# Forgetting attention with the 16 meta keys in a block of their own

**Trace summary.** How to read it: one execution, slowest core, us unless ns; L and a number is a source line. 1 busy time by engine, 2 the same in 40 slices (tenths; PEclk the granted TensorE clock), 3 DMA queues, 4 the chain that set the end, 5 groups by cost and what they waited for, 6 DMA issues and landing times.

```text
span 1661.1 us, 27363 instructions
## 1 busy us (share of the span) xinstructions
PE 1638.8 (99%) x9476; PEld 1484.0 (89%) x9476; DVE 1082.1 (65%) x2320; ACT 774.6 (47%) x1630; POOL 346.6 (21%) x503
## 2 busy tenths in 40 slices
PE   8999999999999999999999999999999999999998
PEld 8999999999999989989988998888888888888886
DVE  7566666635999544364445597778887668774744
ACT  6487887865778433342234333222222434343521
POOL 1323333234322322234533120000000000000242
PEclk9999999999999999999999999999999999999999
DMA  5222212322222554563334332344443764444541
GB/s 181 80 62 58 62 48 60 98 81 69 68 68 58 189 164 162 171 218 124 133 127 127 115 108 97 119 145 134 143 145 131 247 208 116 127 152 123 190 165 76
DMA packets 164347, 205.43 MB, mean 124 GB/s; under 512 B 16168, under 2 KB 113256, under 8 KB 164240
## 3 DMA queue, kind: packets, MB, share of 16 engines
q1 hardware_dynamic: 164240, 204.04, 38.3%
HBM read 144.88 MB, written 57.32 MB: 122 GB/s over the span
## 4 chain that ended last, share of the span: by engine, by line
PE 81%; DVE 9%; issue 4%; ACT 3%; POOL 2%; DMA 1%; SPq 0%; DVEq 0%; POOLq 0%; ACTq 0%
PE gb L543 8%; PE gb L2400 5%; PE sc L3283 5%; PE gb L3283 5%; PE gb L2935 4%; PE gb L2771 4%; PE sc L2935 4%; PE tp L2935 4%; PE tp L3283 4%; PE gb L993 3%; PE gb L994 3%; PE gb L995 3%; PE tp L842 3%; PE sc L2559 3%; PE tp L2559 3%
## 5 line engine op out<-in xcount | busy, mean ns | idle before, releaser
L513 POOL TENSOR_TENSOR wl<-raw,wh 128x256 fp32r<-128x256 f32 x168 | 125.1, 776 | 260.7 <-ACT wh L498 173.5
L993 PE MATMUL gb<-Xh,wh 128*128 128x384 f32 (+1 forms) x504 | 173.1, 343 | 0.0
L994 PE MATMUL gb<-Xh,wl 128*128 128x384 f32 (+1 forms) x504 | 170.9, 339 | 0.0
L995 PE MATMUL gb<-Xl,wh 128*128 128x384 f32 (+1 forms) x504 | 170.9, 339 | 0.0
L3407 POOL TENSOR_TENSOR wl<-raw,wh 128x1024 fp32r<-128x1024 f32 x2 | 5.3, 2628 | 559.6 <-ACT wh L3398 559.6
L543 PE MATMUL gb<-Xh,wh 128*128 128x384 f32 (+1 forms) x288 | 104.0, 361 | 0.0
L543 PE MATMUL gb<-Xh,wl 128*128 128x384 f32 (+1 forms) x288 | 97.6, 339 | 0.0
L543 PE MATMUL gb<-Xl,wh 128*128 128x384 f32 (+1 forms) x288 | 97.4, 338 | 0.0
L993 PEld LDWEIGHTS gb<-Xh,wh 128*128 128x128 f32 x504 | 94.9, 188 | 0.4
L994 PEld LDWEIGHTS gb<-Xh,wl 128*128 128x128 f32 x504 | 94.9, 188 | 0.1
L995 PEld LDWEIGHTS gb<-Xl,wh 128*128 128x128 f32 x504 | 94.8, 188 | 0.0
(11 more groups left out here) (569 smaller groups left out, 4764.5 us busy)
## 6 DMA issues: line engine op xcount, KB each, us to landing
zr<-u_scr SPq DMA_DIRECT2D x91, 256.0 KB, 3.0
raw<-in_w_in SPq DMA_DIRECT2D x70, 256.0 KB, 3.3
u_scr<-ustore SPq DMA_DIRECT2D x26, 576.0 KB, 4.5
u_scr<-ustore SPq DMA_DIRECT2D x13, 768.0 KB, 3.2
sig_scr<-sig SPq DMA_DIRECT2D x16, 576.0 KB, 3.1
raw<-in_w_up SPq DMA_DIRECT2D x36, 256.0 KB, 4.5
kc<-in_cache_fox_k SPq DMA_DIRECT2D x8, 1024.0 KB, 5.7
vc<-in_cache_fox_v SPq DMA_DIRECT2D x8, 1024.0 KB, 7.6
```

Source lines behind the costliest of these rows:

```text
L513: last = nc.gpsimd.tensor_tensor(wl[U.slot][:, q], raw[U.slot][:, q], wh[U.slot][:, q].bitcast(F32), ALU.subtract)
L993: nc.tensor.matmul(bank[:, 0:x1 - x0], wh[U.slot][:, ws], Xh3[:, k, x0:x1], start=(k == 0), stop=False)
L994: nc.tensor.matmul(bank[:, 0:x1 - x0], wl[U.slot][:, ws], Xh3[:, k, x0:x1], start=False, stop=False)
L995: last = nc.tensor.matmul(bank[:, 0:x1 - x0], wh[U.slot][:, ws], Xl3[:, k, x0:x1], start=False, stop=(k == KT - 1))
```

**Timings so far.**

- median of 3 runs: 1664.07 us (1662.11 to 1664.15)
- profiled execution, its time / its span: 1662.88 us / 1661.1 us
- TensorE matmul busy: 1638.8 us, 99% of the span
- TensorE weight load busy: 1484.0 us, 89%
- VectorE / ScalarE / GpSimd busy: 1082.1 / 774.6 / 346.6 us
- chain that ended last: TensorE 81%, VectorE 9%, issue 4%, ScalarE 3%, GpSimd 2%, DMA 1%
- granted TensorE clock: 0.999 of full speed

**Task.**

```python
k_all = concatenate([k_meta, k_prompt])            # 16 + 1024 keys
v_all = concatenate([v_meta, v_prompt])
c = cumsum(concatenate([lf_meta, lf_prompt]))
for each block of 128 queries and each head:
    s = q @ k_all.T * 64 ** -0.5
    s = where(key_frame <= query_frame, s + c_q - c_k, -inf)   # meta keys are always seen
    o = softmax(s) @ v_all
# fox_k_p and fox_v_p return k_all and v_all, rows 0..15 the meta tokens
```

**Change tried.** The key blocks become 16 meta keys alone (block 0, columns 0 to 127 turned, of which rows 16 to 127 meet zero weights) and then full blocks of 128 prompt frames from column 16. The low part of the meta probabilities goes to rows 32 to 47 of PTh's block 0, where the weights hold a second copy of the meta values; block 0 then takes one matmul and no PTl. Block 0 of Vs is zeroed once by VectorE ahead of the stage instead of after it, and filled once per pair of heads. GpSimd's clearing of the tails and TensorE's wait for it are gone. The stores of K and V follow the new blocks, and all wait for the third round.

```diff
-KVB = [P * j for j in range(9)] + [KEYS]
+KVB = [0] + [META + P * j for j in range(8)] + [S0]
+LFB = [P * j for j in range(9)] + [KEYS]
...
-        def fox_tail_pool(pool, n):
-            i = n % 8
-            if n >= 2:
-                pool.wait_ge(tp_full, TURN[n - 2][-1] + 1)
-            nc.gpsimd.memset(u[n % 2][:, fox_w(i):P * (i + 2)], 0.0).then_inc(tail_zero, 1)
...
         def fox_turn_pe(pe, n, j):
             if j == 0:
                 pe.wait_ge(p_scaled, n + 1)
-                pe.wait_ge(tail_zero, n + 1)
             a, b = four_by_four(n % 8 + 2)[j]
-            round_fill(pe, Round(TURN[n][j]), [u[n % 2][:, P * m:P * m + P] for m in range(a, b)])
+            round_fill(pe, Round(TURN[n][j]), [u[n % 2][:, KVB[m]:KVB[m] + P] for m in range(a, b)])
...
         def fox_turned_dve(v, n, j):
...
-            nc.vector.tensor_tensor(PTl3[:, a:b, x:x + P], four(rbank[R.slot])[:, 0:b - a, :],
-                                    PTh3[:, a:b, x:x + P].bitcast(F32), ALU.subtract).then_inc(tp_free[R.slot], 1)
+            y = 1 if j == 0 else 0
+            if y:
+                nc.vector.tensor_tensor(PTh3[32:32 + META, 0, x:x + P], rbank[R.slot][0:META, 0:P],
+                                        PTh3[0:META, 0, x:x + P].bitcast(F32), ALU.subtract).then_inc(meta_lo, 1)
+            nc.vector.tensor_tensor(PTl3[:, a + y:b, x:x + P], four(rbank[R.slot])[:, y:b - a, :],
+                                    PTh3[:, a + y:b, x:x + P].bitcast(F32), ALU.subtract).then_inc(tp_free[R.slot], 1)
...
         def fox_values_pe(pe, G):
...
-            for j in range(2 * e + 3):
+            pe.wait_ge(meta_lo, 2 * G + 2)
+            pe.wait_ge(vs_done, 2 * (H // 2) + 2)
+            nc.tensor.matmul(po[:, o:o + 2 * P], Vs4[:, H % 2, 0, :], PTh3[:, 0, :], start=True, stop=False)
+            for j in range(1, 2 * e + 3):
                 x = P if j == 2 * e + 2 else 0
                 vs = Vs4[:, H % 2, j, :]
-                nc.tensor.matmul(po[:, o + x:o + 2 * P], vs, PTh3[:, j, x:2 * P], start=(j == 0), stop=False)
+                nc.tensor.matmul(po[:, o + x:o + 2 * P], vs, PTh3[:, j, x:2 * P], start=False, stop=False)
                 last = nc.tensor.matmul(po[:, o + x:o + 2 * P], vs, PTl3[:, j, x:2 * P], start=False, stop=(j == 2 * e + 2))
...
         def v_round_act(act, p, r):
...
+            y = 1 if r == 0 else 0
+            if y:
+                act.wait_ge(vm_zero, 1)
+                nc.scalar.activation(Vs4[0:META, :, 0:1, 0:DH], heads_of(rbank[R.slot], 0, 1)[0:META], ACT.Copy).then_inc(tp_hi, 1)
+            nc.scalar.activation(Vs4[:, :, 4 * r + y:b, 0:DH], heads_of(rbank[R.slot], y, b - 4 * r), ACT.Copy).then_inc(tp_hi, 1)
...
+        def meta_values_dve(v, R, n):
+            nc.vector.tensor_tensor(Vs4[0:META, :, 0:1, DH:P], heads_of(rbank[R.slot], 0, 1)[0:META],
+                                    Vs4[0:META, :, 0:1, 0:DH].bitcast(F32), ALU.subtract).then_inc(vs_done, 1)
+            v.wait_ge(vs_done, n + 1)
+            nc.vector.tensor_copy(Vs4[32:32 + META, :, 0:1, :], Vs4[0:META, :, 0:1, :]).then_inc(vs_done, 1)
+        def meta_zero_dve(v):
+            nc.vector.memset(Vs4[:, :, 0:1, :].bitcast(F32), 0.0).then_inc(vm_zero, 1)
...
         def kv_store(sp, p, rounds, p_out, s_out):
-            rounds_read(sp, [Round(r) for r in rounds[0:2]])
-            full = part(O[p_out][0:SEQ, :], p, P).rearrange("(j t) n -> t j n", t=P)
...
+            rounds_read(sp, [Round(r) for r in rounds])
+            full = part(O[p_out][META:KEYS, :], p, P).rearrange("(j t) n -> t j n", t=P)
...
```

More of the change, by code:

```diff
@@ L153, in number_rounds @@
             V_ROUND.setdefault(p, []).append(r)
-            hi += 2
+            hi += 3 if t == 2 else 2
             HI[r] = hi
@@ L429, in layer @@
         ckb_in = [sem(f"ckb_in{h}") for h in range(2)]
-        zero_s, one_set, tail_zero = sem("zero_s"), sem("one_set"), sem("tail_zero")
+        zero_s, one_set = sem("zero_s"), sem("one_set")
         q_kept, k_kept, v_kept = sem("q_kept"), sem("k_kept"), sem("v_kept")
@@ L1353, in v_round_act @@
             act.wait_ge(tp_full, R.n + 1)
-            nc.scalar.activation(Vs4[:, :, 4 * r:b, 0:DH], heads_of(rbank[R.slot], 0, b - 4 * r), ACT.Copy).then_inc(tp_hi, 1)
+            y = 1 if r == 0 else 0
[3 more added lines that the diff above has]
+            nc.scalar.activation(Vs4[:, :, 4 * r + y:b, 0:DH], heads_of(rbank[R.slot], y, b - 4 * r), ACT.Copy).then_inc(tp_hi, 1)
             w = P * len(KVB[4 * r:4 * r + 4])
@@ L1361, in v_round_dve @@
             v.wait_ge(tp_hi, HI[R.n])
-            nc.vector.tensor_tensor(Vs4[:, :, 4 * r:b, DH:P], heads_of(rbank[R.slot], 0, b - 4 * r),
-                                    Vs4[:, :, 4 * r:b, 0:DH].bitcast(F32), ALU.subtract).then_inc(tp_free[R.slot], 1)
+            y = 1 if r == 0 else 0
+            if y:
+                meta_values_dve(v, R, 2 * p)
+            nc.vector.tensor_tensor(Vs4[:, :, 4 * r + y:b, DH:P], heads_of(rbank[R.slot], y, b - 4 * r),
+                                    Vs4[:, :, 4 * r + y:b, 0:DH].bitcast(F32), ALU.subtract).then_inc(tp_free[R.slot], 1)
+        def meta_values_dve(v, R, n):
[5 more added lines that the diff above has]
+            nc.vector.memset(Vs4[:, :, 0:1, :].bitcast(F32), 0.0).then_inc(vm_zero, 1)
         def k_round_act(act, p, r):
@@ L1374, in kv_store @@
         def kv_store(sp, p, rounds, p_out, s_out):
-            rounds_read(sp, [Round(r) for r in rounds[0:2]])
-            full = part(O[p_out][0:SEQ, :], p, P).rearrange("(j t) n -> t j n", t=P)
-            sp.dma_start(full, tm[:, 0:SEQ].rearrange("t (j n) -> t j n", j=8)).then_inc(kv_out, 16)
-            rounds_read(sp, [Round(rounds[2])])
-            sp.dma_start(part(O[p_out][SEQ:KEYS, :], p, P), tm[0:META, SEQ:SEQ + P]).then_inc(kv_out, 16)
+            rounds_read(sp, [Round(r) for r in rounds])
+            full = part(O[p_out][META:KEYS, :], p, P).rearrange("(j t) n -> t j n", t=P)
+            sp.dma_start(full, tm[:, P:9 * P].rearrange("t (j n) -> t j n", j=8)).then_inc(kv_out, 16)
+            sp.dma_start(part(O[p_out][0:META, :], p, P), tm[0:META, 0:P]).then_inc(kv_out, 16)
             sp.dma_start(part(O[s_out], p, P), tm[:, 9 * P:10 * P]).then_inc(kv_out, 16)
@@ L1510, in fox_pool @@
                 p, t = divmod(s, 16)
-                if s < ITEMS:
-                    fox_tail_pool(pool, s)
                 if 4 <= s + 2 < ITEMS:
@@ L1581, in pre_round_pe @@
             pe.wait_ge(cst_in, 96)
-            for n, c0 in enumerate(KVB):
+            for n, c0 in enumerate(LFB):
                 last = nc.tensor.transpose(rbank[R.slot][:, 8 * n:8 * n + 8], lfq[:, c0:c0 + P], ident[0:8, 0:8])
@@ L1627, in pre_round_act @@
             if j == 0:
-                act.wait_ge(vm_zero, 1)
                 nc.scalar.activation(Vs4[0:META, :, 0:1, 0:DH], heads_of(rbank[R.slot], 0, 1)[0:META], ACT.Copy).then_inc(tp_hi, 1)
@@ L1639, in pre_dve @@
             v.wait_ge(pv_done, GROUPS)
-            nc.vector.memset(Vs4[:, :, 0:1, :].bitcast(F32), 0.0).then_inc(vm_zero, 1)
             for g in range(2):
@@ L1661, in pre_round_dve @@
             if j == 0:
[L1662 to L1665, removed]
+                meta_values_dve(v, R, 8)
             a, b = (1, 4) if j == 0 else (0, 4) if j == 1 else (0, 1)
@@ L1820, in swa_values_pe @@
             if G == 0:
-                pe.wait_ge(vs_done, 2)
+                pe.wait_ge(vs_done, 10)
                 rounds_read(pe, [Round(SWA_PRE + 1), Round(SWA_PRE + 2)])
-            pe.wait_ge(meta_lo, 2 * G + 2)
+            pe.wait_ge(meta_lo, ITEMS + 2 * G + 2)
             pe.wait_ge(o_done, GROUPS + (G if G == GROUPS - 1 else G - G % 2))
@@ L3732, in _ @@
             k_split_dve(v, 0)
+            meta_zero_dve(v)
             for c in range(3):
```

**After the run.** The edit hardly moved the run time (+0.15%).

| | before | after |
|---|---|---|
| median (lowest to highest), 20 runs each | 1663.83 us (1662.11 to 1665.59) | 1666.61 us (1664.97 to 1669.23) |
| ratio of after to before, 95% interval | | 1.0015 (1.0009 to 1.0021) |
| profiled execution: span | 1661.1 us | 1664.7 us |
| last value matmul of branch A starts | 364.11 us | 364.77 us |

What follows compares the result with a forecast made beforehand. The prediction took TensorE's queue of matmuls to bound branch A (85 to 368 us, TensorE busy 282.71 of 283 us). Only the removed matmuls counted: 1664.1 - 3.8 = 1660.3 us, range 1657.8 to 1662.8.

Steps and rivals of the forecast that it cites:

- What a removed matmul is worth: Branch A's value matmuls: one fewer for each of 32 pairs, each worth 0.12 us between starts, 3.8 us in all.
- What is added lies off the path: Branch A: VectorE's added work, 64 x 0.14 = 9 us, fits in its 108 us of room and costs nothing.
- strongest way to the other side: Branch A: turn banks free 0.14 us later, all met as waits; 9 us back against 3.8, kernel 1669.5 us.
- I expect the saving to arrive at the end whole: Stages behind branch A: as full of TensorE work (99%), so all 3.8 us saved reach the kernel's end.
- Their going brings nothing: GpSimd's clearing of the tails, 64 x 0.19 us: released nobody late, so dropping it saves nothing.
- The store of V: Starts a round later; may hold ScalarE for some tenths of a microsecond, four times.

**Why the prediction was wrong.**

The prediction was 1660.3 us (1657.8 to 1662.8): 3.8 us less, since TensorE never waits in branch A and issues 32 matmuls fewer, each worth 0.12 us. The kernel took 1666.61 us against 1663.83 before, 2.8 us more.

- **What a removed matmul is worth: right.** The prediction took the distance of two starts, 0.12 us, not the listed duration of 0.28 us. The value matmuls of the 32 pairs took 46.2 us by starts before and 42.4 us after: 3.8 us.
- **"What is added lies off the path": wrong, and this is the step that failed.** It was argued from an average: VectorE had 108 us of idle time in 283, and 9 us more should fit. But VectorE is idle where it waits itself, most of all for TensorE's scores (38.5 us) and ScalarE's copies of turned blocks (18.4 us), and what TensorE needs from it (a PSUM bank read out, the low part of the last blocks) was before the change ready just in time at some steps of every pair of heads: in one, VectorE's split ended at 156.18 us and the matmuls that need it started at 156.39. An operation put ahead of such a release delays TensorE. The trace of before held the sign: the weight loads of three turns already waited for VectorE's split, 0.9 us in all, while the matmul column that was read (282.71 of 283 us) covers such gaps. In the kernel after, leaving out the 16x128 subtraction per item brought the end of branch A forward by 2.9 us (364.77 to 361.88). The prediction's strongest way to the other side had this mechanism: each bank free 0.14 us later, all 9 us of it met as waits. (9 against 3.8 make 1669.3 us, not the 1669.5 it wrote.) VectorE's time did grow by about that, 10.0 us with its changed split alone; about a third of the 9 came as waits.
- **What the sum left out.** The change also gives VectorE two operations of 0.28 us per pair of heads on the meta values, eight in all; the prediction gave them no term. They stand ahead of releases in the fifth and sixth step of a pair of heads, and leaving them out too brought another 2.0 us (361.88 to 359.86), nearly as much as the 2.2 us that they take.
- **The main cause**, then: VectorE's added operations, which delay releases that were just in time. Without both kinds branch A ends 4.9 us earlier (364.77 to 359.86 us) and the kernel takes 1661.70 us instead of 1666.61. Against the kernel before with the matmuls alone taken out (361.23 us) the whole change ends branch A 3.5 us later, which is more than the 2.9 us that the matmuls had brought there. Shown from the other side, VectorE's changed split alone, put into the kernel before without any saving, made branch A 2.1 us longer and the kernel 1665.90 us.
- **"I expect the saving to arrive at the end whole": wrong by a quarter in branch A itself.** With the matmuls alone taken out of the kernel before, branch A ended 2.9 us earlier, not 3.8: the shorter queue meets VectorE's releases sooner, and 0.9 us came back as waits. At the end 1.9 us were left (1661.98 us; the interval of the ratio, 0.9982 to 1.0000, just reaches no change).
- **"Their going brings nothing", of GpSimd's clearing of 112 columns per item: right in sum only.** With the clearing put back the kernel took 1666.53 us, as without. But branch A ended 1.35 us later, as a VectorE copy runs into a GpSimd operation that the clearing delays (0.28 to 0.70 us), and 1.1 us were won at 570 us, where without the clearing two GpSimd copies run into two VectorE operations (0.24 to 0.79 us), and TensorE waits 1.54 instead of 0.39 us.
- **The store of V**, which starts a round later and was thought to hold ScalarE for some tenths: no cost is seen. With VectorE's additions left out and this store as after the change, only waits of 0.1 to 0.2 us at the turns of K are left, and the kernel before without the matmuls has as many.

What stays open: the profiled execution was 3.6 us longer, of which 0.66 us had arrived by the end of branch A and 1.1 came at 570 us. The traced execution of before lies 0.95 us below the median of its kernel (1662.88 against 1663.83), so part of the 3.6 can be its own. About 0.8 us arose in the sliding-window stage between, where all traces lose between 0.05 and 1.65 us against the one trace of before, and 0.8 at 727 us, behind a load for which ScalarE waited 1.42 us and which is late in this trace alone. No run isolated these two. Nor is it shown why GpSimd's gap before its copies is 0.53 us in each of the three traces without the clearing and 0.23 us in the four with it.

**What to carry to other kernels.**

Where one engine is full and the others are not, work put on another engine is free only if it stands behind the release that the full engine needs next; look for the steps in which that release comes within a few tenths of a microsecond of its use, since the average idle share does not show them. A shorter queue on the full engine makes these steps tighter by itself, so expect less than the full price of what was removed. An added operation may be better placed behind the one that frees the bank, or on an engine with no release pending; no run here tried that. Count every operation that the change adds, also those done only a few times.

**What the runs showed of the hardware.**

- VectorE's price of a small operation: 16x128 took 280 ns, as long as 128x128 (283 ns on average), both reading PSUM. Cutting 128 columns off the large one won 126 ns (median 682 to 556). Splitting an operation so costs more than it moves.
- VectorE and GpSimd delay one another when their operations overlap: a VectorE copy of 16x256 took 0.28 us alone and 0.70 beside a GpSimd operation on SBUF data, GpSimd copies of 64x64 took 0.23 us alone and 0.52 and 0.79 us beside VectorE operations that ended just before they did. The Trainium skill, "SBUF — State Buffer", section "SBUF: two separate sides", says that the two share a pair of ports as an exclusive lock, where the VectorE operation runs in a two-port mode or has two inputs in SBUF (then only against a GpSimd operation that reads SBUF): whoever starts first holds it for the whole instruction. These rows agree: the operation that started second is the long one, and it ends 0.10 to 0.15 us after the other.
